# A depthwise conv of 31 taps, moved from TensorE diagonals and VectorE taps to 128x32 column tiles on replicated rows

### What is the reference?

```python
# per layer; x (N,T,D), D = 1024, D_FF = 4096, CONV_W = 31; prompt 8 x 2048 tokens, sample 128 x 4 tokens
mod = silu(c) @ w_ada + b_ada                 # sh1, sc1, g1, sh2, sc2, g2
h = rms(x) * (1 + sc1) + sh1
a_val, a_gate, u, ga, gb = split(h @ w_in)    # five times 1024 columns
a_ext = concat([conv_hist, a_val * sigmoid(a_gate)])
conv = depthwise_conv(a_ext, conv_w) + conv_b  # 31 causal taps per channel
o_a = silu(layer_norm(conv) * ln_g + ln_b) @ w_conv_out
pooled = trailing_means(u, windows 2, 4, 8, 16, one per group of 256 channels) - u
o_b = (pooled @ pool_mix * pool_scale) @ w_pool_out
m = sigmoid(ga) * o_a + sigmoid(gb) * o_b
x = x + g1 * (m @ w_out)
h2 = rms(x) * (1 + sc2) + sh2
x = x + g2 * (square(relu(h2 @ w_ff1)) @ w_ff2)
y = rms(x) * final_g                          # and the last 30 rows of a_ext, the last 15 of u_ext
```

### What was edited?

The whole conv goes to TensorE in a new form. For a chunk of 128 channels VectorE copies the conv input, 32 channels at a time, onto all four partition quadrants, each copy shifted by 8 columns more (16 copies of 32 partitions x 520 columns). A matmul with K = 128 and 32 output columns then sums four taps of 32 channels; eight groups of four such matmuls, one for each output quadrant, give 32 taps (the last weight is zero) of 128 channels in one bank. GpSimd builds the weights, 32 blocks of 128x32 per chunk. VectorE moves the result out of PSUM and adds the bias. All 8 banks go into one rotation. For tiles 1 to 3 the whole conv, and its layer norm, stand in stage A of the tile and in the MLP of the tile before; VectorE applies both the scale and the shift of the layer norm; in tile 0 they are moved forward to stages U and G0.

```diff
-T_PE = 8
+AR = NT + 8
-def conv_slots(): ...                     # spreads 23 VectorE taps per chunk over the stages
+COPY_AT = {s: c for c, s in enumerate([("A", 3), ("A", 5), ("A", 7), ("F1", 0), ("F1", 3), ("F1", 6), ("F1", 9), ("F1", 12)])}
+MULT_AT = {s: c for c, s in enumerate([("A", 5), ("A", 7), ("F1", 2), ("F1", 4), ("F1", 7), ("F1", 10), ("F1", 13), ("F1", 16)])}
+OUT_AT = {s: c for c, s in enumerate([("A", 7), ("F1", 1), ("F1", 4), ("F1", 6), ("F1", 9), ("F1", 12), ("F1", 15), ("F1", 18)])}
+LN_SUM_AT, LN_BC_AT = ("F1", 24), ("F2", 0)
+LN_AT = {("F2", 2 + 3 * c): c for c in range(NCH)}
...
-        dgp = [sb(f"dgp{i}", [128, T_PE, 128], BF16) for i in range(2)]
+        wq = [sb(f"wq{i}", [128, 32, 32], BF16) for i in range(3)]
+        rep_t0 = [rep_at(tqn[:].bitcast(BF16)[:, i * 4 * AR:(i + 1) * 4 * AR]) for i in range(2)]
+        rep_r2 = [rep_at(r2f[:, 24 * 512 + 192 + i * 4 * AR:24 * 512 + 192 + (i + 1) * 4 * AR]) for i in range(2)]
+        rep_po = rep_at(pooled[:].rearrange("p c n -> p (c n)")[:, 0:4 * AR])
...
 # TensorE
-            order, held, bank_free = [0, 1, 2, 3], set(), {}
+            order, held, bank_free = list(range(8)), set(), {}
             def conv_pe(t, j):
-                b = 4 + j % 4
-                ntap = CW if t == 0 else T_PE
-                for k0 in range(0, ntap, T_PE):
...
-                    for k in range(k0, k0 + n):
-                        q.wait_ge(name, value + (k - k0 + 1 if name == "act_diag" else 0))
-                        m = pe.matmul(psum[b][:, 0:NT], lhsT=dgp[g % 2][:, k - k0, :], rhs=aext[:, j, k:k + NT], start=k == 0, stop=k == ntap - 1)
+                u = 8 * t + j
+                b = take(("conv", t, j))
+                q.wait_ge("pool_wq", u + 1)
+                q.wait_ge("dve_rep", u + 1)
+                for g in range(8):
+                    for c in range(4):
+                        m = pe.matmul(psum[b][32 * c:32 * c + 32, 0:NT], lhsT=wq[u % 3][:, 4 * g + c, :], rhs=rep(t, j)[:, c, g:g + NT], start=g == 0, stop=g == 7)
+                m.then_inc(s["pe_conv"], 1)
+                give(b, "dve_cf", u + 1)
...
             def hook_A0(j):
-                if j == 3:
-                    conv_pe(0, 0)
-                if j == 5:
-                    mod_half(G1, 0)
-                    conv_pe(0, 1)
-                    conv_pe(0, 2)
-                if j == 7:
-                    mod_half(G1, 1)
-                    conv_pe(0, 3)
+                if j >= 1:
+                    conv_pe(0, j - 1)
+                if j in (5, 7):
+                    mod_half(G1, j // 7)
             # likewise: chunk 7 at U 0 (were 4, 5 at U 3, 7 and 6, 7 at G0 0, 3); ln_sum(0) at U 4 and
             # ln_bc(0) at U 6 (were G1 4 and G1 6)
...
             def conv_slot(t, stage, i):
-                if t > 0 and (stage, i) in PAIRS:
-                    p = PAIRS[stage, i]
-                    conv_pe(t, 2 * p)
-                    conv_pe(t, 2 * p + 1)
+                if not 0 < t < NTILES:
+                    return
+                if (stage, i) in MULT_AT:
+                    conv_pe(t, MULT_AT[stage, i])
+                if (stage, i) == LN_SUM_AT:
+                    ln_sum(t)
+                if (stage, i) == LN_BC_AT:
+                    lb[t] = ln_bc(t)
...
 # VectorE
-            def taps(t, count):
...
-                    dve.scalar_tensor_tensor(out=ps[:, 0:NT], in0=aext[:, j, k:k + NT], scalar=cw[:, j, k:k + 1], in1=ps[:, 0:NT],
-                                             op0=ALU.mult, op1=ALU.add).then_inc(s["dve_tap"], 1)
+            def conv_rep(t, j):
+                q.wait_ge("dve_a", 8 * t + j + 1)
...
+                for r in range(4):
+                    for c in range(4):
+                        m = dve.tensor_copy(out=rep(t, j)[32 * r:32 * r + 32, c, :], in_=aext[32 * c:32 * c + 32, j, 8 * r:8 * r + AR])
+                m.then_inc(s["dve_rep"], 1)
+            def conv_out(t, j):
...
+                dve.tensor_scalar(out=cf[:, j, :], in0=psum[bank_at["conv", t, j]][:, 0:NT], scalar1=vecs[:, CONV_B, j:j + 1], scalar2=None,
+                                  op0=ALU.add).then_inc(s["dve_cf"], 1)
-            def ln_apply(t, j):
-                dve.tensor_tensor(out=o, in0=cf[:, j, :], in1=psum[bank_at["lnb1", t]][:, 0:NT], op=ALU.mult).then_inc(s["dve_ltn"], 1)
+            def ln_mul(t, j):
+                dve.tensor_tensor(out=cf[:, j, :], in0=cf[:, j, :], in1=psum[bank_at["lnb1", t]][:, 0:NT], op=ALU.mult).then_inc(s["dve_lmul"], 1)
+            def ln_add(t, j):
+                dve.tensor_tensor(out=cf[:, j, :], in0=cf[:, j, :], in1=psum[bank_at["lnb2", t]][:, 0:NT], op=ALU.add).then_inc(s["dve_ladd"], 1)
...
 # ScalarE: its diagonals (184 small scaled copies in tile 0), conv_out and ln_copy go; squares (conv_sq) and the silu (ln_out) stay
+            def ln_out(t, j):
+                q.wait_ge("dve_ladd", 8 * t + j + 1)
+                if t > 0:
+                    q.wait_ge("pe_F1", 32 * t)
...
             def stage_F(t):
                 for j in range(32):
                     q.wait_ge("pe_F1", 32 * t + j + 1)
+                    if t < LAST and j == 24:
+                        q.wait_ge("pe_conv", 8 * (t + 1) + 8)
...
 # GpSimd: diag_build and ln_add go
+            def weights_build(u):
+                if u >= 3:
+                    q.wait_ge("pe_conv", u - 2)
+                pool.tensor_tensor(out=wq[u % 3][:, :, :], in0=mask[:].unsqueeze(1).to_broadcast([128, 32, 32]),
+                                   in1=cwr[:, u % 8, :].unsqueeze(2).to_broadcast([128, 32, 32]), op=ALU.mult).then_inc(s["pool_wq"], 1)
...
 # host layout: weights of tap 8r + g for channel 32c + i on partition 32r + i (tap 31 is zero)
+    cw32 = np.zeros((32, D), np.float32)
+    cw32[0:CW] = f(conv_w[0])
+    cwr = cw32.reshape(4, 8, NCH, 4, 32).transpose(0, 4, 2, 1, 3).reshape(128, NCH * 32)
```

More of the change, by code:

```diff
@@ L243, in build_nc @@
         s_t = sb("s_t", [128, NCH, NT], BF16)
-        tq = [sb(f"tq{i}", [128, NT]) for i in range(2)]
+        tqn = sb("tqn", [128, 5 * NT])
+        tq = [tqn[:, i * NT:(i + 1) * NT] for i in range(2)]
+        tn = [tqn[:, i * NT:(i + 1) * NT] for i in range(2, 5)]
         tqc = [sb(f"tqc{i}", [128, NT]) for i in range(2)]
         tp = [sb(f"tp{i}", [128, NT + 16]) for i in range(4)]
-        tn = [sb(f"tn{i}", [128, NT]) for i in range(3)]
         ts = sb("ts", [128, NT])
@@ L334, in merged_ready @@
             return ("pool_msum", 6 * t + k + 1) if k < 6 else ("dve_msum", 2 * t + k - 5)
[L337 to L350, removed]
         SMP = {k: i + 1 for i, k in enumerate([("A", 0), ("A", 1), ("A", 2), ("A", 3), "U", "G0", "G1", "PO", "CO", "O",
@@ L374, in take @@
                 return b
[L376 to L383, removed]
             def give(b, name, value):
@@ L469, in ln_bc, with ln_end @@
             def ln_bc(t):
-                b = take(("lnb2", t))
+                b1 = take(("lnb1", t), hold=True)
+                q.wait_ge("dve_ldiag1", t + 1)
+                pe.matmul(psum[b1][:, 0:NT], lhsT=ones[:, :], rhs=dgA[:].rearrange("p q n -> p (q n)"), start=True, stop=True).then_inc(s["pe_ln_bc"], 1)
+                b2 = take(("lnb2", t), hold=True)
                 q.wait_ge("dve_ldiag2", t + 1)
[L472 to L476, removed]
+                pe.matmul(psum[b2][:, 0:NT], lhsT=ones[:, :], rhs=dgB[:].rearrange("p q n -> p (q n)"), start=True, stop=True).then_inc(s["pe_ln_bc"], 1)
+                return b1, b2
+            def ln_end(t, banks):
+                give(banks[0], "dve_lmul", 8 * t + 8)
+                give(banks[1], "dve_ladd", 8 * t + 8)
             def sln_sum():
@@ L688, in stage_F @@
                     for k in range(32):
-                        if k % 8 == 0 and t < LAST:
+                        if k % 8 == 0:
                             conv_slot(t + 1, "F2", 4 * j + k // 8)
@@ L706, in stage_F @@
                     give(sp, "dve_sres", 2)
+                if t < LAST:
+                    ln_end(t + 1, lb[t + 1])
             nb, lb, mg, merged = {}, {}, {}, {}
@@ L853, in vector_program @@
             q = Waits(dve, s)
-            n = {"step": 0, "tn": 0, "tap": 0}
+            n = {"step": 0, "tn": 0}
             dg_free, tn_free = {}, {}
@@ L984, in sln_apply @@
                 dve.tensor_tensor(out=cfs[:], in0=cfs[:], in1=vecs[:, LN_B, :].unsqueeze(2).to_broadcast([128, NCH, NW]), op=ALU.add).then_inc(s["dve_sln"], 1)
-            def taps(t, count):
-                for _ in range(count):
-                    done = n["tap"] - 184 * (t - 1)
-                    p, r = divmod(done, 46)
-                    k, j = T_PE + r // 2, 2 * p + r % 2
-                    if r < 2:
-                        q.wait_ge("pe_conv", 8 * t + j + 1)
-                    else:
-                        q.wait_ge("dve_tap", n["tap"] - 1)
-                    ps = psum[bank_at["conv", t, j]]
```

(201 more changed lines are left out.)

278 lines of the change are left out of this document (74 added, 204 removed).

### What does the profiler show before the change?

How to read it: one execution, slowest core, us unless ns; L and a number is a source line. 1 busy time by engine, 2 the same in 40 slices (tenths; PEclk the granted TensorE clock), 3 DMA queues, 4 the chain that set the end, 5 groups by cost and what they waited for, 6 DMA issues and landing times.

```text
span 1221.7 us, 18841 instructions; the slowest of 8 cores (1217.8 to 1221.7 us)
## 1 busy us (share of the span) xinstructions
PE 1097.8 (90%) x6151; PEld 524.6 (43%) x6266; DVE 693.2 (57%) x1082; ACT 521.4 (43%) x984; POOL 471.7 (39%) x413
## 2 busy tenths in 40 slices
PE   1698986889999999959999999989999999979994
PEld 1343433344455455424444444434444444424442
DVE  1310565456887677535699687546996885520012
ACT  3244882435465214524456215536463145146410
POOL 4133847183132256536222438463122364520011
PEclk9998998899999999979999999989999999979997
DMA  9998879588989999985799888955999646425422
GB/s 182 180 174 134 151 137 171 146 202 163 149 127 168 196 167 197 233 232 136 149 169 176 194 181 235 252 164 118 191 262 195 181 141 207 138 69 157 153 70 69
DMA packets 40638, 205.10 MB, mean 168 GB/s; under 512 B 4016, under 2 KB 4400, under 8 KB 26544
## 3 DMA queue, kind: packets, MB, share of 16 engines
q0 software_dynamic: 20160, 76.62, 43.0%
q1 hardware_dynamic: 20384, 127.28, 33.1%
HBM read 237.58 MB, written 45.34 MB: 232 GB/s over the span
## 4 chain that ended last, share of the span: by engine, by line
PE 76%; DMA 6%; DVE 5%; issue 4%; ACT 4%; POOL 4%; POOLq 0%; DVEq 0%; ACTq 0%; SPq 0%
PE ps L671 18%; PE ps L692 18%; PE ps L453 6%; PE ps L579 6%; PE ps L627 4%; PE ps L648 4%; PE ps L529 4%; PE ps L524 4%; PE ps L557 3%; DMA ring<-wblk 3%; PE ps L604 2%; ACT dgp L1384 2%; DMA yo<-xT 2%; POOL tn L1797 2%; PE ps L510 1%
## 5 line engine op out<-in xcount | busy, mean ns | idle before, releaser
L997 DVE SCALAR_TENSOR_TENSOR ps<-aext,cw_sb,ps 128x512 f32<-128x512 bf16 x552 | 368.7, 747 | 4.9 <-PE ps L453 4.8
L671 PE MATMUL ps<-s_t,ring 128*128 128x512 bf16 x999 | 230.2, 383 | 4.9 <-ACT s_t L1361 1.9
L692 PE MATMUL ps<-r2f,ring 128*128 128x512 bf16 x1002 | 221.2, 379 | 1.2
L1700 POOL TENSOR_TENSOR accN<-accN,tq 128x512 f32<-128x512 f32 x84 | 106.9, 1272 | 270.6 <-ACT tq L1344 258.3
L671 PEld LDWEIGHTS ps<-s_t,ring 128*128 128x128 bf16 x1024 | 98.7, 98 | 122.8 <-issue 10.9
L692 PEld LDWEIGHTS ps<-r2f,ring 128*128 128x128 bf16 x1024 | 99.6, 98 | 119.3
L1344 ACT ACTIVATE tq<-xT 128x512 f32<-128x512 f32 x84 | 51.7, 625 | 218.0 <-DVE xT L1155 185.1
L1676 POOL DMA_DIRECT2D ring<-wblk x72 | 52.9, 736 | 232.6 <-PE ps L671 68.1
L579 PE MATMUL ps<-h,ring 128*128 128x512 bf16 x499 | 116.5, 386 | 5.6 <-DVE modT L901 4.4
L1155 DVE SCALAR_TENSOR_TENSOR xT<-ps,modT,xT 128x512 f32<-128x512 f32 x32 | 24.0, 750 | 159.0 <-PE ps L692 159.0
L453 PE MATMUL ps<-aext,dgp 128*128 128x512 bf16 x428 | 102.3, 390 | 12.0 <-POOL dgp L1710 6.2
(11 more groups left out here) (162 smaller groups left out, 1324.8 us busy)
## 6 DMA issues: line engine op xcount, KB each, us to landing
ring<-wblk POOLq DMA_DIRECT2D x72, 1024.0 KB, 14.4
ring<-wscr SPq DMA_DIRECT2D x68, 1024.0 KB, 7.0
wscr<-ring SPq DMA_DIRECT2D x32, 1024.0 KB, 11.1
xT<-xin SPq DMA_DIRECT2D x8, 1024.0 KB, 10.5
yo<-xT SPq DMA_DIRECT2D x12, 512.0 KB, 7.3
yo<-xT SPq DMA_DIRECT2D x8, 256.0 KB, 4.0
ncs_old<-sconv SPq DMA_DIRECT2D x1, 1664.0 KB, 17.1
xT<-shist POOLq DMA_DIRECT2D x4, 272.0 KB, 24.7
```

What stands on the lines that cost most here:

```text
L671: m = pe.matmul(psum[b][:, 0:NT], lhsT=wcol(slot, k, jj), rhs=s_t[:, k, :], start=k == 0, stop=k == 7)
L692: m = pe.matmul(psum[b][:, 0:NT], lhsT=slot[:, k * 128:(k + 1) * 128], rhs=r2f[:, k * 512:(k + 1) * 512], start=k == 0, stop=k == 31)
L997: dve.scalar_tensor_tensor(out=ps[:, 0:NT], in0=aext[:, j, k:k + NT], scalar=cw[:, j, k:k + 1], in1=ps[:, 0:NT], op0=ALU.mult, op1=ALU.add ...
L1700: pool.tensor_tensor(out=accN[:, :], in0=accN[:, :], in1=tq[i % 2][:, :], op=ALU.add).then_inc(s["pool_acc"], 1)
```

### How long did it take before?

| what | value |
| --- | --- |
| median of 3 executions | 1222.47 us (1219.89 to 1222.73) |
| profiled execution, its own time | 1223.25 us |
| its span on the slowest core | 1221.7 us (cores 1217.8 to 1221.7) |
| granted TensorE clock, mean | 0.962 |
| PE busy | 1097.8 us (90%) |
| DVE busy | 693.2 us (57%) |
| ACT busy | 521.4 us (43%) |
| POOL busy | 471.7 us (39%) |
| chain that ended last | PE 76%, DMA 6%, DVE 5%, issue 4%, ACT 4%, POOL 4% |

### What was predicted before the run?

TensorE was taken to bound the kernel. Conv matmuls -28 us, diagonal waits of 6.2 + 4.8 us and 12 us of the layer norm's wait sum to -51; 13 us charged for new waits leave -38: 1184 us, range 1163 to 1214.

### What happened to the run time?

Change in run time: +2.6%.

The changed kernel is slower: its undisturbed executions took 1253.35 and 1253.75 us, against a median of 1222.52 us before; the ratio is 1.0259 (95% interval 1.0234 to 1.0284).

What follows compares the result with a forecast made beforehand.

Steps and rivals of the forecast that it cites:

- TensorE bounds the kernel, and the old conv cost 95 us of it: Whole kernel before: TensorE busy 90% of the span; 440 conv matmuls of 0.216 us cost 95 us, 54 in tile 0.
- taking VectorE's 369 us of taps away: VectorE's 552 tap operations run beside TensorE, so removing them was said to give nothing by itself.
- Four column tiles stream together, 0.26 us per group: New conv: four 128x32 matmuls overlap, estimated 0.26 us per group, 2.1 us per chunk, 67 us in all, -28 us.
- The rival named as strongest, tiles in turn: New conv: column tiles do not overlap, 221 us replace 95, +126 us, kernel near 1325 us; slower in all 0.11.
- A chunk's copies take 3.5 us and fit into the MLP's slots: VectorE: 16 quadrant copies per chunk, an estimated 3.5 us; in tiles 1 to 3 they fit the MLP's slots.
- the 0.224 us of another copy: Time of a 128x128 f32 copy in the kernel before, from which the 3.5 us per chunk were estimated.
- Tile 0 gains 37 us of TensorE's work and 11 us of waits for diagonals, and loses 13 to new waits: Tile 0: conv falls from 54 to 17 us, diagonal waits of 6.2 + 4.8 us go, 13 us are charged against it.
- the charge: Tile 0: 13 us for weight and VectorE waits, hidden before, that appear when its stage is squeezed by some 37 us.
- The layer norm's wait of 21.2 us gives 12 us: Conv projection waits 21.2 us for the layer norm's output; 12 us of it were taken as gain.
- that chain (store, load, norm): Tile 1: next tile's input, behind a store of 18.7 us and a load of 10.0 us, holds the same stretch.
- 9 us longer for their conv matmuls: Tiles 1 to 3: TensorE's conv matmuls were to rise from 41 to 50 us.

### Why the forecast of 1184 us failed

The main cause of the slowdown is the 16 quadrant copies per chunk on VectorE, which TensorE waits for: in F1 because GpSimd's operations hold them, in stage A because sixteen of them are too long even when nothing holds them. With 4 wide copies in their place (the conv then sums other rows) and all else as it was the kernel took 1184.05 us, 68 us less than the change. With all 512 copies in place, but 29 of GpSimd's 32 weight builds left out (the other chunks take the weights of the first three), it took 1211.05 us, 41 us less, and with GpSimd's additions shortened too 1198.6 us, 54 us less. The sums of stage lengths on the slowest core of each run show what each remedy reached, in us:

| stretch | before | the change | builds left out | and short additions | four wide copies |
| --- | --- | --- | --- | --- | --- |
| tile 0, A to O | 247.4 | 241.9 | 237.4 | 222.4 | 226.1 |
| A of tiles 1 to 3 | 102.9 | 114.3 | 112.8 | 113.0 | 101.3 |
| F1 of tiles 0 to 2 | 196.2 | 247.2 | 226.5 | 220.7 | 222.3 |
| CO of tiles 1 and 2 | 55.8 | 54.0 | 39.7 | 45.9 | 42.5 |
| whole span | 1221.7 | 1252.2 | 1209.7 | 1193.9 | 1183.3 |

In F1 the hold is the whole of the wait: with GpSimd out of the way 26.5 us went, and fewer copies brought no more. In stage A of tiles 1 to 3 it is the plain length: taking GpSimd's work away gave 1.5 us at most, the wide copies 13.0. In tile 0 both matter, and the shortened additions also help there in another way, as TensorE waits for their sum. In the CO stages the cores of one run differ by up to 16 us (38.4 to 54.0 in the change), so what the copies have to do with the gain there is not shown.

Point by point:

- **TensorE bounds the kernel, and the old conv cost 95 us of it.** Right as far as shown: before the change TensorE was busy 90% of the span, and VectorE had 5% of the chain that ended last. That taking VectorE's 369 us of taps away is worth nothing by itself fits this, but no run took them away alone.
- **Four column tiles stream together, 0.26 us per group.** Right, a little better: 32 matmuls took 1.92 to 1.94 us, 0.24 us per group. A test that replaced them by 8 full-width matmuls that read one of the four copies each, with all copies made, gained only 7 us. The rule of the Trainium skill, in TensorEngine Tiling (Array Packing), section Key Properties, that different tiles load weights and multiply in parallel, agrees: 32 loads of about 0.096 us each, 3.1 us in a row, fit into these 1.92 us. The rival named as strongest, tiles in turn, with 1325 us, was the wrong one.
- **A chunk's copies take 3.5 us and fit into the MLP's slots.** This is the step that failed. The 3.5 us were reckoned from the 0.224 us of another copy. Alone, a copy took 0.288 us and a set of sixteen 4.8 us; beside GpSimd a set took 8.4 us, or 12.0 where GpSimd worked through two chunks. With the eviction of 0.75 us that is over 9 us per chunk, where TensorE needs 7.1 us (three blocks of the MLP at 1.73 us and a conv unit of 1.92). That GpSimd would lengthen the copies stood nowhere in the sum. F1 of tile 1 took 81.0 us with the waits and 70.5 us without them, both with GpSimd's builds and additions cut and with wide copies. The difference of 10.5 us is the waits themselves, 8.9 us, and one conv unit that ran in 3.48 in place of 1.92 us, at a fallen clock. For stage A of tiles 1 to 3 the sum had nothing either; there the first set, 5.0 us long, stands straight in front of TensorE's first conv unit, and each turn got 2.8 to 4.4 us longer.
- **The trace before showed the hold.** VectorE's operation with two SBUF inputs (L1038, pooling) is at most 0.69 us long where GpSimd rests, and had a median of 1.44 us in the 24 cases of 32 that met a GpSimd tensor operation (1.18 us over all), while the 552 taps, with an input in PSUM, had a median of 0.747 us whether they met one or not. The change moved VectorE from the second kind to copies from SBUF to SBUF. The Trainium skill's page SBUF — State Buffer, section SBUF: two separate sides, states the rule: a VectorE copy in a fast two-port mode and a GpSimd operation take one pair of ports as a lock, for the whole instruction. The traces agree on the hold: 70 of 512 copies met a tensor operation of GpSimd and had nearly all of the 66.8 us of excess, and 54 of the 57 long ones ended 0.14 to 0.16 us after such an operation. In which mode the copies ran no trace here shows.
```profile
L1038 DVE SCALAR_TENSOR_TENSOR pooled<-tp,r2f x32: 677/1184/1569, 131.8 to 1014.4; 128x512 bf16<-128x512 f32 x32
```
  That is the view of this line in the trace of the kernel before: minimum, median, maximum in ns.
- **Tile 0 gains 37 us of TensorE's work and 11 us of waits for diagonals, and loses 13 to new waits.** The first two held, the charge was far too small: the forecast had the tile 35 us shorter, and it got 5.5 us shorter. The terms that grew: in its stage A VectorE had 52.65 of 67.8 us to do, and the stage fell to 53.7 us with wide copies. In U and G the layer norm, now early, makes TensorE wait: 10.4 us for GpSimd's sums, and 17.6 us at the gates, because its products stand behind the sample rows' conv in VectorE's queue. With that conv cut to 2 of 30 taps the 17.6 us fell to 1.8, and U and G from 120.2 to 102.0 us.
- **The layer norm's wait of 21.2 us gives 12 us.** On the slowest core this missed too: the wait went whole, but TensorE's wait for the sum of the next norm rose from 28.8 to 46.7 us, net 3 us. The forecast had named that chain (store, load, norm). On the other cores it came nearer: the CO stages of tiles 1 and 2, where the wait stood, got 10 us shorter in the median of the eight cores (53.8 to 43.9 us).
- **The clock.** It was left out of the sum. The granted clock fell from 0.962 to 0.944, after waits: conv units took 3.5 to 3.6 us at the lower level, 1.92 at the higher.

That the run with wide copies took just the forecast time of 1184 us is luck, and no proof of the other terms. Its errors cancelled: tile 0 got 21 us shorter there, not 35; stages A, F1, F2 and G of the other tiles, which the forecast had 9 us longer for their conv matmuls, came out even; and the last tile's F1 and F2 took 4 us less, for which the forecast had no term.

### What carries over to other kernels?

Before work goes onto VectorE as SBUF-to-SBUF copies, set beside each set of copies what GpSimd does in the same slot, and add the two times, less the one copy that runs beside each operation of GpSimd: 4.8 us of copies beside three operations of 4.5 us in all took 8.4 us (4.8 + 4.5 - 3 x 0.29), beside six of 9.0 us they took 12.0 us (the sum gives 12.1). Then ask the same of the copies alone: in stage A 5.0 us of them stood straight in front of the matmul that needed them. Look in the trace before for an operation that also reads only SBUF and whose median lies far above its minimum; an engine with 57% busy time can still have no room where the new work must stand. Work whose result TensorE needs in a few slots should not stand in one queue with long work that nothing waits for.

### What was new about the hardware?

- A copy of 32 partitions costs as much as one of 128: 0.288 against 0.290 us (medians). In a row the wide ones start 0.20 us apart, those that change quadrants 0.30 us apart; which of the two differences, width or quadrant, makes the gap is not shown.
- VectorE's operations with a PSUM input were not lengthened by GpSimd in either trace: of 552 taps 195 overlapped one, with a median of 0.747 us and a maximum of 0.757, the others 0.747 and 0.752.
- Going from column tiles to full width and back costs little: from the first matmul of a conv unit to the next work it is 1.86 us with 32 column-tile matmuls, change of form included, and 1.73 us with 8 full-width ones. The 0.16 us of idle time that many rows show behind a unit is a matmul missing from the trace: the block behind it counts 7, 15 or 23 matmuls, where 8, 16 or 24 were issued.
